# Input scaling one slot sooner on VectorE, rotary sum of q on GpSimd in four pieces

## What was changed

The scaling of an input block moves one slot sooner in VectorE's order: from slot 4 to slot 3 of the same group, and from slot 0 to slot 7 of the group before. The sum of q on GpSimd, one instruction of 128x1024, becomes four of 128x256; the semaphore is still raised once, by the last.

```diff
--- before.py
+++ after.py
@@ -982,14 +982,14 @@
                         oT(0, 0)
                     if k < 63:
                         mask(k + 1)
-                    if sl == 0 and 0 < g < NG - 1:
-                        h(2 * g + 3)
-                    elif sl == 2 and 2 * g + 4 < NBLK:
+                    if sl == 2 and 2 * g + 4 < NBLK:
                         var(2 * g + 4)
-                    elif sl == 4 and 2 * g + 4 < NBLK:
+                    elif sl == 3 and 2 * g + 4 < NBLK:
                         h(2 * g + 4)
                     elif sl == 6 and 2 * g + 5 < NBLK:
                         var(2 * g + 5)
+                    elif sl == 7 and 2 * g + 5 < NBLK:
+                        h(2 * g + 5)
                     elif last and sl == 0:
                         low(0)
                     elif last and sl == 7:
@@ -1316,7 +1316,9 @@
                 e.wait_ge(s["dsw"], 64 * (q + 1))
                 if g > 0:
                     e.wait_ge(s["p_sc"], 8 * (g - 1) + 4 * u + 4)
-                e.tensor_tensor(out=TQ[:, 4 * u:4 * u + 4, :], in0=RQA, in1=RQS, op=ALU.add).then_inc(s["g_T"], 1)
+                for c in range(4):
+                    m = e.tensor_tensor(out=TQ[:, 4 * u + c, :], in0=RQA[:, c, :], in1=RQS[:, c, :], op=ALU.add)
+                m.then_inc(s["g_T"], 1)
 
             def rot_k(g):
                 e.wait_ge(s["v_kv"], g + 1)
```

## The computation

```python
h = rms_norm(x, norm_w)                        # x * rsqrt(mean(x*x) + eps) * norm_w
proj = jnp.einsum('btd,de->bte', h, w_in)      # split into a_q, a_k, a_v, a_gate, b_q, ...
q = rope(a_q, positions)                       # 16 heads of 64: a*cos plus swapped halves*sin
k = rope(a_k, positions)                       # 2 heads
o_a = sliding_window_attention(q, k, v, sinks) * silu(a_gate)      # window 128
o_b = gated_linear_attention(...)              # then rms_norm and * silu(b_gate)
merged = sigmoid(m_a) * (o_a @ w_a) + sigmoid(m_b) * (o_b @ w_b)
out = rms_norm(x + merged @ w_out, final_norm_w)
```

## Baseline

| what | value |
|---|---|
| three timed runs | 755.93, 777.95, 835.64 us |
| median | 777.95 us |
| profiled execution: its own time, and the span of its slowest core | 757.88 us, 756.3 us |
| spans of the eight cores | 750.6 to 756.3 us |
| granted TensorE clock of the cores | 0.976 to 0.982 |
| TensorE busy (matmul) | 688.5 us, 91% |
| VectorE, ScalarE, GpSimd busy | 57%, 36%, 25% |
| share of the chain that ended last | TensorE 81%, VectorE 5%, issue 5%, DMA 4%, ScalarE 3%, GpSimd 1% |

### Profiler output for the unedited kernel

The page is one execution under the profiler, slowest core; times in us unless marked ns, Lnnn a source line. Parts: engine busy times, 40 slices in busy tenths (PEclk is TensorE's granted clock), DMA queues, the critical chain, the costliest instruction groups (busy, mean ns, idle before and its releaser), DMA issues.

```text
span 756.3 us, 16405 instructions; the slowest of 8 cores (750.6 to 756.3 us)
## 1 busy us (share of the span) xinstructions
PE 688.5 (91%) x6320; PEld 548.9 (73%) x6320; DVE 430.9 (57%) x682; ACT 274.3 (36%) x419; POOL 186.3 (25%) x152
## 2 busy tenths in 40 slices
PE   0618799999999999999999999999999999999993
PEld 0516688888888888886987858778587685876961
DVE  5545657676768777663554464454644545554453
ACT  2232343434343434235332453324532236232321
POOL 3024101112111111120141421504215043160420
PEclk9959799999999999999999999999999999999997
DMA  9999922328632223189985014121130120302113
GB/s 198 192 188 237 185 71 78 112 78 172 169 113 78 85 78 112 51 179 177 178 175 103 22 35 126 44 73 54 42 126 16 41 87 15 127 15 70 57 42 139
DMA packets 33194, 78.28 MB, mean 103 GB/s; under 512 B 4475, under 2 KB 7163, under 8 KB 33118
## 3 DMA queue, kind: packets, MB, share of 16 engines
q1 hardware_dynamic: 22142, 55.54, 24.3%
q0 software_dynamic: 10976, 21.69, 18.3%
HBM read 71.91 MB, written 17.56 MB: 118 GB/s over the span
## 4 chain that ended last, share of the span: by engine, by line
PE 81%; DVE 5%; issue 5%; DMA 4%; ACT 3%; POOL 1%; DVEq 0%; SPq 0%; POOLq 0%; ACTq 0%
PE bigB L260 27%; PE bigA L260 27%; PE bigA L270 7%; PE bigB L270 6%; PE ps L311 2%; DMA ws<-w_units 2%; PE pk L323 2%; DMA r<-r 1%; PE tp L334 1%; PE ps L464 1%; PE tp L487 1%; PE pk L478 1%; PE ps L466 1%; DVE r L637 1%; PE tp L278 1%
## 5 line engine op out<-in xcount | busy, mean ns | idle before, releaser
L260 PE MATMUL bigB<-hR,ws 128*128 128x256 bf16 x1568 | 184.7, 277 | 0.1
L260 PE MATMUL bigA<-hR,ws 128*128 128x256 bf16 x1504 | 174.7, 275 | 4.6 <-DMA ws<-w_units 4.6
L260 PEld LDWEIGHTS bigB<-hR,ws 128*128 128x128 bf16 x1568 | 154.3, 100 | 22.8 <-issue 2.4
L260 PEld LDWEIGHTS bigA<-hR,ws 128*128 128x128 bf16 x1504 | 146.8, 99 | 25.6 <-issue 6.5
L1085 ACT ACTIVATE ra<-ps 128x1024 bf16<-128x1024 f32 x60 | 61.3, 1022 | 84.5 <-PE ps L311 84.5
L1319 POOL TENSOR_TENSOR ra<-r 128x1024 bf16<-128x1024 f32 x16 | 37.6, 2349 | 149.4 <-DMA r<-r 149.4
L260 PE MATMUL bigA<-GR,ws 128*128 128x256 bf16 x544 | 62.2, 273 | 2.6 <-DVE r L794 1.0
L260 PEld LDWEIGHTS bigA<-GR,ws 128*128 128x128 bf16 x544 | 52.6, 98 | 9.9 <-issue 3.8
L717 DVE TENSOR_TENSOR ra<-ra,maskF 128x1024 bf16<-128x1024 bf16 x60 | 52.1, 869 | 11.4 <-ACT ra L1085 11.4
L260 PE MATMUL bigB<-GR,ws 128*128 128x256 bf16 x480 | 54.8, 272 | 1.5 <-DVE GR L744 0.8
L260 PEld LDWEIGHTS bigB<-GR,ws 128*128 128x128 bf16 x480 | 46.5, 98 | 7.7 <-issue 2.1
(11 more groups left out here) (170 smaller groups left out, 1035.2 us busy)
## 6 DMA issues: line engine op xcount, KB each, us to landing
ws<-w_units POOLq DMA_DIRECT2D x18, 1024.0 KB, 17.1
x<-x SPq DMA_DIRECT2D x27, 512.0 KB, 4.1
r<-r SPq DMA_DIRECT2D x64, 128.0 KB, 2.3
out<-x SPq DMA_DIRECT2D x15, 512.0 KB, 4.8
hscr<-hR SPq DMA_DIRECT2D x8, 512.0 KB, 2.9
yscr<-ys SPq DMA_DIRECT2D x16, 256.0 KB, 2.6
hR<-hscr SPq DMA_DIRECT2D x8, 512.0 KB, 3.4
ys<-yscr SPq DMA_DIRECT2D x16, 256.0 KB, 2.6
```

The source lines that it names most:

```text
L260: m = e.matmul(p[:, c * 256:(c + 1) * 256], lhsT=w[:, k, c * 128:(c + 1) * 128], rhs=src[:, k, :], start=(k == 0), stop=(k == 7))
```

## Timing with the edit

Change in run time: -0.89%.

The kernel became faster by a little under 1%: its time is 0.9911 of that before, 95% interval 0.9888 to 0.9934.

The account below looks back on a forecast made before the run. TensorE, busy 91% of the span, was taken as the bound. Savings of 2.3, about 1.1, some 1.6 and perhaps 1.5 us, less 0.5 to 1 at the start, were called about 5: 756 to 751.5 us, range 746 to 759.

Parts of the forecast that it names:

- the mask could start after one piece: At group boundaries: with the sum of q in pieces, VectorE's mask need not stand still for GpSimd's whole 2.35 us sum.
- The rival: Strongest way to slower: each colliding mask stretches up to 1 us more over some eight boundaries; no chance of its own.
- the scaling one slot sooner takes away the transpose waits: Attention loop, 80 to 440 us: scaling done well before its transpose, removing 2.3 us in five TensorE waits.
- The term for the boundaries: Attention loop, 80 to 440 us: 2.3 us of transpose waits and about 1.1 us of mask waits removed.
- The term for the first group: Of TensorE's 2.13 us mask wait some 1.6 us go, and perhaps 1.5 us of slow matmuls after it.
- The row that it rested on: First group: a mask of half the size takes 2.41 us beside a sum of q; TensorE waits 2.13 us.
- The cost at the start: The first sum of q, on the starting chain, becomes longer in four pieces and costs 0.5 to 1 us.
- The mean of 833 ns: Time of a 256-wide sum on GpSimd, so four take up to 3.3 us instead of 2.35.

## Looking back

### Why the prediction was right, and where its terms were not

Forecast were 751.5 us, range 746 to 759; measured were 749.14 us, and the median span of the cores fell by 6.4 us. The mechanism was right. The main cause of the gain is that a mask on VectorE no longer stands still behind the sum of q on GpSimd: at each of five group boundaries a mask of 0.68 us had taken about 2.4 us, and the product of probabilities and values and the transposes behind it came 0.92 us later for it. Those five give 4.6 of the 6.4 us. With the sum left whole but started behind the mask, the same boundaries became 4.5 us shorter; with the scaling moved and the sum left to collide, only 2.8 us.

Point by point:

- That the mask could start after one piece: right, 0.78 us instead of 2.40. The rival, that the pieces would follow each other without letting VectorE in and end near 762 us, did not happen: four pieces took 2.76 us undisturbed, 3.22 us with a mask among them, and 4.21 us with a mask and a scaling.
- That the scaling one slot sooner takes away the transpose waits: it does, but the four pieces alone take them away too, since the scaling had been late only because the mask ahead of it was. The prediction gave each part its own saving and added them. The parts overlap: on the five boundaries 2.8 us for the scaling alone, 4.6 for the pieces alone, 4.6 for both. And of the 2.8 about 1 us came at one boundary where the new order let the mask start just ahead of the sum.
- The term for the boundaries, 2.3 us of transpose waits and 1.1 us of mask waits, was too small: 3.4 us forecast, 4.6 measured. The waits shown were 0.47 and 0.20 us at a boundary, the true delay 0.92 on average (4.6 over five). At one of them, from the start of a dense product to the start of the next product with values it was 3.86 us before and 3.50 after, a delay of 0.36 us where the wait said 0.20; from there to the next dense product 1.64 and 1.12 us, a delay of 0.52 where the wait said 0.47. The idle time before a matmul counts from the modelled end of the one ahead, and that lies behind the point at which the next one can start: after the change the product with values starts at 210.62 us, and the dense product ahead of it ends at 210.78 by the profile. These 0.16 us are what the first of the two waits lacked. The rows of before, to set beside those of after (207.12, 210.62 and 211.74 us):

```profile
210.84 3.66 PE L260 MATMUL bigB<-hR,ws 128*128 128x256 bf16 x32
...
214.70 0.40 PE L323 MATMUL pk<-ra 128*128 128x65 bf16 x8 [0.20 <-DVE ra L717]
...
216.34 3.66 PE L260 MATMUL bigA<-GR,ws 128*128 128x256 bf16 x32
```

- The term for the first group was too large. It was 1.6 us of a wait for a mask of half the size, stretched to 2.41 us beside a sum, and 1.5 us of slow matmuls behind it; about 1.6 us in all came. The row that it rested on was true of one core in eight, the slowest, on which the sum came just as that mask began; on the other seven that slot took 2.2 us and not 4.2, and there was no such wait to save. What those seven did lose was a wait of a dense product for the second rotary product of q, 0.9 to 2.0 us before and 0.2 to 1.2 after. How the 1.6 us divide between the two parts of the change is not shown.
- The cost at the start, 0.5 to 1 us: the first sum did become longer, from 2.33 to 2.76 us, but the first normalisation starts at 52.2 us as before. A difference of 0.4 us cannot be seen among cores whose starts lie 3 us apart. The mean of 833 ns from which up to 3.3 us was worked out held one sum of 1.60 us; the other seven took 0.71 to 0.73.

The terms as listed add up to 5.5 to 6.0 us, that is 750.0 to 750.5 us; the forecast called them about 5 and took 4.5 off. That the total came out near has luck in it: 1.2 us too little at the boundaries and 1.5 us too much in the first group went opposite ways, and the cost forecast at the start was not seen.

### What to carry to other kernels

Look for the same instruction at two very different durations: a stretched instruction on VectorE counts as busy, and no list of waits names the engine that holds it up. When it overlaps a GpSimd instruction each time, try to cut that instruction into pieces or to move its start; a start that is put off can meet the next instruction instead, as it did here (another mask, stretched to 1.91 us). Size a gain by the distance from start to start across two traces, and look up a costly row on the other cores before it goes into a sum.

### What the runs showed of the hardware

The exclusion works both ways, and the one that starts first wins. With the scaling moved and the sum left whole, a sum that began at 204.65 us held a mask that followed it for 2.44 us; a mask that began 0.12 us ahead of a sum took 0.69 us and the sum 2.78 instead of 2.35. It holds for the float32 scaling too, which reads two tensors of SBUF: 1.74 us beside the pieces, 1.28 without them.

A VectorE instruction that reads one of its two tensors from PSUM was not held: after the change the product L739 took 0.41 us at 208.08, while the pieces ran from 207.94 to 211.16, and before it 16 of these products, on the eight cores together, started inside a whole sum and took 0.41 to 0.42 us. An instruction that reads a single tensor of SBUF can be held all the same. With the sum put off, a float32 tensor cast to bf16 (L765) took 1.22 us beside it on every core, and 0.42 before, while the instruction ahead of it (L762), which reads one tensor from PSUM, took 0.74 us inside the same sum and 0.74 outside one:

```profile
321.43 2.35 POOL L1323 TENSOR_TENSOR ra<-r 128x1024 bf16<-128x1024 f32 x1 [11.78 <-DVE ra L717]
...
322.00 0.74 DVE L762 SCALAR_TENSOR_TENSOR lowf<-lows,cst_sb,bigA 96x512 f32<-96x512 bf16 x1
...
322.84 1.22 DVE L765 CAST lowm<-lowf 96x512 bf16<-96x512 f32 x1
```

Of the case of two SBUF tensors the Trainium skill says this outright on the page "SBUF — State Buffer", section "SBUF: two separate sides": VectorE and GpSimd share one pair of ports, and "the shared pair is an exclusive lock, not a bandwidth split", taken by whichever instruction starts first, a VectorE instruction with two SBUF inputs being one that needs it. The traces agree: each time the one that started first kept its usual duration, and the other took longer (0.69 and 2.78 us where the mask was first, 2.35 and 2.44 where the sum was). In them the lock is given back between the pieces, as it would be if each were held for one instruction: the first piece takes 0.72 us, the mask follows, and the second piece takes 1.17 us beside it.

Cutting the sum cost little: 2.76 us for four pieces against 2.33 us for the whole, 0.43 us for three more instructions. The time from the start of the first sum to the start of the next GpSimd instruction says the same, 2.73 against 2.30 us.
